# Order of loads, pooling steps, spatial gate and output adds in one decoder layer

### What is the reference?

```python
x_new = layer(x, c, prefix, ...)      # x: 2048 prompt rows of 1024 per core, and 16 sample rows
h = rmsnorm(x, norm_gain) * (1.0 + scale[:, None]) + shift[:, None]
a, ga, u, v, gb, ma, mb = jnp.split(h @ w_in, ...)     # widths 512 x5, 1024 x2
ya = pool_mixer(a, ...) * silu(ga)    # trailing means over 2/4/8/16 positions minus the token, then pool_w
u, v = gelu(u), layernorm(gelu(v))
yb = u * (tril(W_s) @ v + b) * silu(gb)                # in chunks of 128 positions
merged = sigmoid(ma) * (ya @ w_branch_a) + sigmoid(mb) * (yb @ w_branch_b)
y = rmsnorm(x + gate[:, None] * (merged @ w_out)) * final_gain
```

### Which lines change?

The x tiles 4 to 7, 8 to 11 and 12 to 15 are now started when w_a, w_v and x tile 11 have landed; before, tile 4 waited for the last shift weight and the rest for nothing of the kind. The 28 steps of the pooling are listed one by one: 20 behind u pieces, 4 among the gb pieces, 4 behind the first ga pieces. The spatial gate of group g stands with the gb pieces of group g. Pooling sums and the product of u and the spatial gate are written as scalar_tensor_tensor instead of tensor_tensor. Each output tile waits for the merged columns it reads, not for all. GpSimd does both residual adds and the root for a tile behind the adds of the next tile; the scale 1/D of the mean square moves into ScalarE's square.

```diff
+    pool_order = [(g, half) for g in range(4) for half in (1, 0)]
+    steps = [("pool", g, half, i) for g, half in pool_order for i in range(g + 2)]
     for g in range(4):
         for p in range(5):
-            order += [("u", g, p)]
-            if g > 0 and p < 4:
-                order += [("sgu", g - 1, p)]
-            if g > 1 and p == 4:
-                order += [("pool", g - 2, 1), ("pool", g - 2, 0)]
+            order += [("u", g, p)] + steps[:1]
+            steps = steps[1:]
     order += [("W", "ma1"), ("sgu", "s")]
     for g in range(4):
         for p in range(5):
-            order += [("gb", g, p)]
-            if g == 0 and p < 4:
-                order += [("sgu", 3, p)]
-            if g in (1, 2) and p == 0:
-                order += [("pool", g + 1, 1), ("pool", g + 1, 0)]
+            order += ([("sgu", g, p)] if p < 4 else steps[:1]) + [("gb", g, p)]
+            steps = steps[1:] if p == 4 else steps
         if g == 0:
             order += [("W", "mb1")]
     for g in range(4):
         for p in range(5):
-            order += [("ga", g, p)]
+            order += [("ga", g, p)] + steps[:1]
+            steps = steps[1:]
         if g == 0:
             order += [("W", "bab1")]
...
                 pe.wait_ge(s("pooled"), at("pooled", (g, 0)))
+                pe.wait_ge(s("pooled"), at("pooled", (g, 1)))
...
-                pe.wait_ge(s("merged"), at("merged", (7, 4)))
+                pe.wait_ge(s("merged"), at("merged", (7, next(p for p in range(5) if columns(t).stop <= PIECES[p][1]))))
...
+        def add(out, x, y):
+            return e.scalar_tensor_tensor(out, x, 1.0, y, ALU.mult, ALU.add)
+
+        def pool_step(g, half, i):
 
             w, L = WINDOWS[g], NS + half * 1024
-            steps = g + 1
-            src, n = apool[:, g, :], 0
-            for i in range(steps):
+            base = L - (w - (2 << (i - 1))) if i else 0
+            if i:
+                dve.wait_ge(s("p_step"), at("p_step", (g, half, i - 1)))
+            if i <= g:
                 far = 1 << i
-                c0 = L - (w - 2 * far)
-                dst = pt[i % 2]
+                c0, dst = L - (w - 2 * far), pt[i % 2]
                 if i == 0:
-                    if (g, half) != (0, 1):
-                        dve.wait_ge(s("pooled"), at("pooled", (g, "high") if half == 0 else (g - 1, 0)))
+                    if (g, half) != pool_order[0]:
+                        before = pool_order[pool_order.index((g, half)) - 1]
+                        dve.wait_ge(s("pooled"), at("pooled", before))
                     new, old = apool[:, g, c0:L + 1024], apool[:, g, c0 - 1:L + 1023]
                 else:
-                    dve.wait_ge(s("p_step"), at("p_step", (g, half, i - 1)))
+                    src = pt[(i - 1) % 2]
                     new, old = src[:, c0 - base:L + 1024 - base], src[:, c0 - far - base:L + 1024 - far - base]
-                e.tensor_tensor(dst[:, 0:L + 1024 - c0], new, old, ALU.add).then_inc(s("p_step"), up("p_step", (g, half, i)))
-                src, base = dst, c0
-            dve.wait_ge(s("p_step"), at("p_step", (g, half, steps - 1)))
+                add(dst[:, 0:L + 1024 - c0], new, old).then_inc(s("p_step"), up("p_step", (g, half, i)))
+                return
+            src = pt[g % 2]
             if half == 0:
                 e.tensor_tensor(src[:, 0:16], src[:, 0:16], small[:, K_INVC + g * 16:K_INVC + (g + 1) * 16], ALU.mult).then_inc(
                     s("p_first"), up("p_first", g))
                 dve.wait_ge(s("p_first"), at("p_first", g))
-            e.scalar_tensor_tensor(apool[:, g, L:L + 1024], apool[:, g, L:L + 1024], -float(w), src[:, 0:1024], ALU.mult, ALU.add).then_inc(
-                s("pooled"), up("pooled", (g, "high" if half else "low")))
+            ins = e.scalar_tensor_tensor(apool[:, g, L:L + 1024], apool[:, g, L:L + 1024], -float(w), src[:, 0:1024], ALU.mult, ALU.add)
             if half == 0:
                 dve.wait_ge(s("psum"), at("psum", 0))
-                e.scalar_tensor_tensor(apool[:, g, 0:NS], aT[:, g, 0:NS], 1.0 - w, psumT[:, g, :], ALU.mult, ALU.add).then_inc(
-                    s("pooled"), up("pooled", (g, 0)))
+                ins = e.scalar_tensor_tensor(apool[:, g, 0:NS], aT[:, g, 0:NS], 1.0 - w, psumT[:, g, :], ALU.mult, ALU.add)
+            ins.then_inc(s("pooled"), up("pooled", (g, half)))
...
-                e.tensor_tensor(ug[:, g, c0:c0 + 512], ug[:, g, c0:c0 + 512], s_mid[n % 2][:, :, :].rearrange("p i t -> p (i t)"), ALU.mult).then_inc(
-                    s("us"), up("us", (g, b)))
+                e.scalar_tensor_tensor(ug[:, g, c0:c0 + 512], ug[:, g, c0:c0 + 512], 1.0, s_mid[n % 2][:, :, :].rearrange("p i t -> p (i t)"),
+                                       ALU.mult, ALU.mult).then_inc(s("us"), up("us", (g, b)))
             elif stage == "pool":
-                g, half = at_
+                g, half, i = at_
                 dve.wait_ge(s("a"), at("a", (g, 4)))
                 dve.wait_ge(s("d_nv"), 32)
-                pool_half(g, half)
+                pool_step(g, half, i)
...
                     bk = full(("out", t, hh))
-                    if hh == 0 and n > 1:
-                        dve.wait_ge(s("x_new0"), at("x_new0", outs[n - 2]))
+                    if n > 1:
+                        dve.wait_ge(s("x_new"), at("x_new", (outs[n - 2], hh)))
                     gain = gate_s[0:P, half] if t == SAMPLE else gateB[0:P, half]
                     e.tensor_tensor(gt[0:P, :], bk[0:P, :], gain, ALU.mult).then_inc(s("gated"), up("gated", (t, hh)))
-                dve.wait_ge(s("gated"), at("gated", (t, 1)))
-                e.tensor_tensor(x_out[t][0:P, 512:D], x_out[t][0:P, 512:D], gt[0:P, :], ALU.add).then_inc(s("x_new1"), up("x_new1", t))
...
-        def root(key, var, plus, inv, done, P, by):
-
-            e.tensor_scalar(plus, var, by, EPS, ALU.mult, ALU.add).then_inc(s("eps"), up("eps", (done, key)))
-            pool.wait_ge(s("eps"), at("eps", (done, key)))
-            e.tensor_tensor(inv, plus, negh[0:P, :], ALU.pow).then_inc(s(done), up(done, key))
+        def root(inv, mean, sem, key):
+
+            e.tensor_scalar(inv, mean, EPS, 1.0, ALU.add, ALU.mult).then_inc(s("eps"), up("eps", (sem, key)))
+            pool.wait_ge(s("eps"), at("eps", (sem, key)))
+            e.tensor_tensor(inv, inv, negh[0:rows[key], :], ALU.pow).then_inc(s(sem), up(sem, key))
...
-                P, gt = rows[t], gated[(2 * outs.index(t)) % 4]
-                pool.wait_ge(s("gated"), at("gated", (t, 0)))
-                e.tensor_tensor(x_out[t][0:P, 0:512], x_out[t][0:P, 0:512], gt[0:P, :], ALU.add).then_inc(s("x_new0"), up("x_new0", t))
+                P, n = rows[t], outs.index(t)
+                for hh in range(2):
+                    half = slice(hh * 512, (hh + 1) * 512)
+                    pool.wait_ge(s("gated"), at("gated", (t, hh)))
+                    e.tensor_tensor(x_out[t][0:P, half], x_out[t][0:P, half], gated[(2 * n + hh) % 4][0:P, :], ALU.add).then_inc(
+                        s("x_new"), up("x_new", (t, hh)))
+
+            elif stage == "fin":
+                t = at_[0]
                 pool.wait_ge(s("yy"), at("yy", t))
-                root(t, ss2[0:P, t:t + 1], ms2[0:P, t:t + 1], r2[0:P, t:t + 1], "r2", P, 1.0 / D)
+                root(r2[0:rows[t], t:t + 1], ss2[0:rows[t], t:t + 1], "r2", t)
...
-                if t == 4:
-                    sp.wait_ge(s("d_shift1"), 16)
+                if t in (4, 8, 12):
+                    behind = {4: "d_a", 8: "d_v", 12: "d_x11"}[t]
+                    sp.wait_ge(s(behind), 16)
```

More of the change, by code:

```diff
@@ L182, in emit @@
     negh = const("negh", [128, 1], F32)
-    ss, ms, rr, ve, rstd, ss2, ms2, r2 = [const(n, [128, 17], F32) for n in ("ss", "ms", "rr", "ve", "rstd", "ss2", "ms2", "r2")]
+    ss, rr, rstd, ss2, r2 = [const(n, [128, 17], F32) for n in ("ss", "rr", "rstd", "ss2", "r2")]
     mv = const("mv", [128, 17, 2], F32)
@@ L515, in act_program @@
                     out = xn_s
-                e.activation(out[0:P, :], x_in[t][0:P, :], AF.Square, accum_out=ss[0:P, t:t + 1]).then_inc(s("xx"), up("xx", t))
+                e.activation(out[0:P, :], x_in[t][0:P, :], AF.Square, scale=D ** -0.5, accum_out=ss[0:P, t:t + 1]).then_inc(s("xx"), up("xx", t))
             elif stage == "E" and at_[0] != "s":
@@ L583, in act_program @@
                 P = rows[t]
-                act.wait_ge(s("x_new0"), at("x_new0", t))
-                act.wait_ge(s("x_new1"), at("x_new1", t))
+                act.wait_ge(s("x_new"), at("x_new", (t, 1)))
                 if t != 8:
                     act.wait_ge(s("yy"), at("yy", outs[outs.index(t) - 1]))
-                e.activation(jk[0:P, :], x_out[t][0:P, :], AF.Square, accum_out=ss2[0:P, t:t + 1]).then_inc(s("yy"), up("yy", t))
+                e.activation(jk[0:P, :], x_out[t][0:P, :], AF.Square, scale=D ** -0.5, accum_out=ss2[0:P, t:t + 1]).then_inc(s("yy"), up("yy", t))
     def dve_program(e):
```

(35 more changed lines are left out.)

### What did one profiled run look like?

One profiled execution on the slowest core, in us unless ns is written; L12 is line 12 of the kernel. 1 busy time (PEld: TensorE's weight loads), 2 busy tenths in 40 slices (PEclk: granted clock), 3 DMA queues, 4 the chain that ended last, 5 costly groups with the idle time before them and its releaser, 6 DMA issues.

```text
span 510.4 us, 7264 instructions; the slowest of 8 cores (506.7 to 510.4 us)
## 1 busy us (share of the span) xinstructions
PE 415.8 (81%) x2402; PEld 223.7 (44%) x2402; DVE 250.8 (49%) x359; ACT 146.3 (29%) x274; POOL 151.1 (30%) x205
## 2 busy tenths in 40 slices
PE   1211686959999949939999999999999998999940
PEld 1211333435466525515555555555555554444420
DVE  1102125654467999993432222222223232799996
ACT  3202563634323413212332222222221211222221
POOL 4200314343240038920012222222421212444442
PEclk9999869889999979978999999999999999999995
DMA  8999999907579006050004200000990002943233
GB/s 200 167 156 212 195 229 200 195 9 90 69 100 167 11 1 84 0 82 1 3 0 57 37 1 0 1 2 1 111 139 0 1 0 39 301 202 123 94 136 148
DMA packets 27990, 45.49 MB, mean 89 GB/s; under 512 B 1464, under 2 KB 21424, under 8 KB 27937
## 3 DMA queue, kind: packets, MB, share of 16 engines
q0 software_dynamic: 19792, 19.92, 29.7%
q1 hardware_dynamic: 8161, 25.10, 15.8%
HBM read 56.13 MB, written 9.27 MB: 128 GB/s over the span
## 4 chain that ended last, share of the span: by engine, by line
PE 63%; DVE 13%; DMA 12%; issue 6%; POOL 3%; ACT 1%; SPq 1%; DVEq 0%; POOLq 0%; ACTq 0%
PE pbk L351 34%; PE pbk L491 12%; DMA w_v<-w_in 10%; PE pbk L462 5%; DVE pt L613 5%; PE pbk L467 5%; PE pbk L402 4%; DMA xins<-xs 2%; DVE s_mid L726 1%; DVE st L685 1%; DVE xlo L785 1%; POOL rr L795 1%; DVE apool L620 1%; POOL rstd L795 1%; DVE gated L777 1%
## 5 line engine op out<-in xcount | busy, mean ns | idle before, releaser
L836 POOL TENSOR_TENSOR mergedT<-sma,smb 128x412 bf16<-128x412 bf16 (+1 forms) x40 | 38.6, 965 | 168.2 <-DVE smb L753 168.2
L750 DVE TENSOR_TENSOR sma<-pbk,sma 128x412 bf16<-128x412 f32 (+1 forms) x40 | 23.5, 588 | 115.5 <-PE pbk L462 115.5
L491 PE MATMUL pbk<-w_out,mergedT 128*128 128x512 bf16 (+1 forms) x272 | 60.8, 387 | 2.2 <-POOL mergedT L836 2.2
L351 PE MATMUL pbk<-hT,w_ma 128*128 128x412 bf16 (+1 forms) x320 | 62.4, 338 | 0.0
L351 PE MATMUL pbk<-hT,w_mb 128*128 128x412 bf16 (+1 forms) x320 | 62.4, 338 | 0.0
L578 ACT ACTIVATE sma<-pbk 128x412 bf16<-128x412 f32 (+1 forms) x40 | 20.6, 515 | 96.2 <-PE pbk L351 96.2
L491 PEld LDWEIGHTS pbk<-w_out,mergedT 128*128 128x128 bf16 (+1 forms) x272 | 26.7, 99 | 36.2 <-issue 5.7
L351 PEld LDWEIGHTS pbk<-hT,w_ma 128*128 128x128 bf16 x320 | 31.0, 98 | 25.5 <-issue 1.2
L351 PEld LDWEIGHTS pbk<-hT,w_mb 128*128 128x128 bf16 x320 | 31.2, 98 | 24.7
L828 POOL TENSOR_TENSOR ug<-ug,sgb 128x412 bf16<-128x412 bf16 (+1 forms) x20 | 28.4, 1446 | 42.7 <-DVE ug L720 41.0
L351 PE MATMUL pbk<-hT,w_a 128*128 128x412 bf16 (+1 forms) x160 | 29.9, 348 | 9.3 <-DMA w_a<-w_in 9.3
(11 more groups left out here) (127 smaller groups left out, 546.1 us busy)
## 6 DMA issues: line engine op xcount, KB each, us to landing
xin<-xp SPq DMA_DIRECT2D x8, 512.0 KB, 9.7
xhi<-xp SPq DMA_DIRECT2D x8, 512.0 KB, 25.7
xlo<-xp SPq DMA_DIRECT2D x8, 512.0 KB, 11.7
yp<-xhi SPq DMA_DIRECT2D x8, 512.0 KB, 2.7
yp<-xlo SPq DMA_DIRECT2D x8, 512.0 KB, 2.6
w_scale<-w_ada POOLq DMA_DIRECT2D x2, 1024.0 KB, 20.1
w_shift<-w_ada POOLq DMA_DIRECT2D x2, 1024.0 KB, 31.4
w_ma<-w_in POOLq DMA_DIRECT2D x2, 1024.0 KB, 17.2
```

The costliest lines, as they stand in the source:

```text
L351: ins = e.matmul(bk[:, 0:c1 - c0], w[:, k, j * 128:(j + 1) * 128], hT[:, k, c0:c1], start=k == 0, stop=k == 7)
L491: ins = e.matmul(bk[0:P, :], mergedT[:, k, columns(t)], slot_of[f"out{hh}"][:, k, :], start=k == 0, stop=k == 7)
L750: e.tensor_tensor(sma[n % 3][:, 0:w], bk[:, 0:w], sma[n % 3][:, 0:w], ALU.mult).then_inc(s("t1"), up("t1", (i, p)))
L836: e.tensor_tensor(mergedT[:, i, c0:c1], sma[n][:, 0:c1 - c0], smb[n][:, 0:c1 - c0], ALU.add).then_inc(s("merged"), up("merged", (i, p)))
```

### How fast was the old version?

| what | us |
|---|---|
| time, median of 3 runs | 512.04 |
| span of the profiled execution, slowest core | 510.4 |
| PE busy | 415.8 (81%) |
| DVE busy | 250.8 (49%) |
| POOL busy | 151.1 (30%) |
| ACT busy | 146.3 (29%) |
| w_a has arrived, its matmuls start | 50.1 |
| w_v has arrived, its matmuls start | 67.9 |
| the wait of TensorE for a bank in the ga stage ends | 228.5 |
| output matmuls, start and end | 430.4, 489.5 |

### What was predicted before the run?

It took the kernel as bound by transfers in the first 96 us, then by VectorE in the u, gb and ga stages and the output tiles. Middle -11, output -7, front -1: 512 to 493 us, 8 times in 10 between 483 and 505.

### What happened to the run time?

Change in run time: +0.95%.

The changed kernel took 516.2 us (515.42 to 517.14, 4 runs) beside 511.68 us for the kernel before on the same chip: a ratio of 1.0095, with a 95% interval of 1.0069 to 1.012. It is slower by 1%, a difference clear of the noise but within the 2% that the prediction gave a chance of 0.17, where 493 us was forecast.

A forecast was written before the change was run, and what follows sets the result against it.

The forecast's parts named there:

- The output stage, forecast at -5 us by its period: Output tiles: without VectorE's add, the period falls from 4.13 to 3.85 us, GpSimd's estimated load; -5 us over 17 tiles.
- The contention, sized at 0.25 us per tile: Output tiles: GpSimd's work, about 3.6 us free of contention, was taken as 3.85 us beside VectorE's final product.
- The rival put ahead of the result, mutual blocking: GpSimd and VectorE block each other on SBUF operands: output period 4.9 us, gb slowed 8 us, late x tiles 5 us; about 522 us.
- The start of the output matmuls, forecast at -3 us: Output: the output matmuls start earlier, which gives -3 us.
- The middle, forecast at -11 us: u, gb and ga stages: TensorE's waits of 6.4 and 7.7 us (14.1 us) go, some 3 us of new waiting comes.
- The 3 us for GpSimd's products: Middle: the spatial gate runs wholly beside GpSimd's gb products, so some 3 us of new waiting before ga can start.
- The front, forecast at -1 us: Front: w_a and w_v land some us earlier, but x tiles 8 to 11 start late and are awaited in the v stage; -1 us.
- The drain: End of the output: the second add in the drain costs +1 us.

### Why was the prediction wrong?

The main cause of the measured slowdown is the output stage: with both residual adds on GpSimd and the root of a tile behind the adds of the next, VectorE and GpSimd wait for each other in a ring, and an output tile takes 5.59 us instead of 4.13 us. Put alone into the kernel before, this part made it 1.045 times as long (534.2 against 511.5 us); with this part alone taken back out of the changed kernel, it took 0.973 times the kernel before (512.5 against 527.1 us, measured side by side). So the rest of the change is worth 2.7%, and the new output stage alone turned that into a loss.

**The output stage, forecast at -5 us by its period, is the step that failed.** The prediction took the period to be the load of the busiest engine: two adds of 1.27 us, a root of 0.55 us and small steps, 3.6 us, and 3.85 us with some contention. Each engine's load was read rightly, but the order in which the two programs stand was not followed. VectorE runs gating of t, final product of t-1, gating of t+1; GpSimd runs adds of t, root of t-1, adds of t+1. So the final product of t-1 waits for the root, the root stands behind the adds of t, and the adds of t+1 wait for a gating that stands behind the final product. Going round from the trace: 0.83 us from gating to adds, 2.57 to the root, 0.99 to the final product, 1.20 to the next gating, 5.59 us, none of it overlapped between the two engines. Moving VectorE's final product one tile later brought the period to 4.42 us; moving root and final product together left it at 5.60 us. Before the change no such ring bound: VectorE went through two gatings, its add and the final product in 4.13 us with no idle bracket, as these rows of its timeline show:

```profile
479.67 1.28 DVE L777 TENSOR_TENSOR gated<-pbk,gateB 128x512 f32<-128x512 f32 x2
...
481.05 1.63 DVE L779 TENSOR_TENSOR xlo<-xlo,gated 128x512 f32<-128x512 f32 x1
482.61 1.27 DVE L785 SCALAR_TENSOR_TENSOR xlo<-xlo,r,fg_bc 128x1024 f32<-128x1024 f32 x1
```

**The contention, sized at 0.25 us per tile, was sized too small for an open ring, and was not what made this kernel slow.** In the changed kernel adds and final product never meet: 2.49 and 1.28 us. Once they do, with the final product moved one tile later, the two adds take 3.47 us and the product 2.21 us. With the product taken off VectorE (put on ScalarE, with final_gain left out) the adds were back at about 2.5 us and the period at some 3.5 us. The rival put ahead of the result, mutual blocking with a period of 4.9 us, thus named a real cost, 0.99 us a tile, but not the one at work. Its 522 us lies near the 516 us measured by luck: the period was 5.59 us, not 4.9, and the slower gb stage and the late x tiles that it also counted came to little, as those stretches got 12.1 and 1.9 us shorter. The Trainium skill, SBUF — State Buffer, section "Who interferes with whom", says that a VectorE instruction with two SBUF inputs contends with a GpSimd instruction that reads SBUF, and one with at most one SBUF input outside VectorE's two-port modes doesn't. The traces agree on both: the product of two SBUF tiles went from 1.28 to 2.21 us, the gating with one input in a bank stayed at 0.69 us.

**The start of the output matmuls, forecast at -3 us, was right.** The merge and the step to the first output matmul became 2.4 us shorter. The first output tiles now wait only for the columns that they read, and TensorE's wait of 2.2 us for the last merged columns is gone.

**The middle, forecast at -11 us, was right in size, in part by luck.** The u, gb and ga stages took 99.4 instead of 111.5 us, -12.1 us. Both waits of TensorE went away, 6.4 us for the spatial gate's bank and 7.7 us in the ga stage. Of new waiting 3 us were forecast ahead of ga, for GpSimd's products; it was 5.6 us, before the first gb matmul and for another reason.

What made up for it was a term that the prediction did not have. The granted clock of the stretch rose from 0.92 to 0.97, and the same 571 matmuls kept TensorE busy for 93.8 instead of 97.0 us, 3.2 us less. In the kernel before, the clock was 0.50 for the 3.6 us behind the wait of 7.7 us (the lower level, 1.2 GHz) and 0.78 in the next 4 us, and it was 0.66 from 184 to 190 us, where the wait of 6.4 us ends; in the changed kernel there is only one such stretch, 0.50 for the 3.6 us behind the new wait.

The 3 us for GpSimd's products did not show as a wait of TensorE, though VectorE's product of u and the gate took up to 1.78 us beside them, with a median of 0.80. On the other side VectorE had less to do: the sums within pooling took 1.71 us (median) while many of them ran beside GpSimd's products, and 1.23 us where most of them now run, in the u stage with GpSimd idle. The new wait comes from VectorE's start; VectorE in the changed kernel:

```profile
152.09 1.23 DVE L595 SCALAR_TENSOR_TENSOR pt<-apool 128x1024 f32<-128x1024 bf16 x1 [5.60 <-DMA nvs<-vg]
...
179.65 0.65 DVE L716 SCALAR_TENSOR_TENSOR s_smp<-pbk,small,Bs 128x16 f32<-128x16 f32 x4
```

The first pooling step waited 5.60 us for the transfer out of the last normalised v rows (7.2 us from issue to landing), because the pooling's scratch lies on the same bytes. Before, spatial gate products stood ahead of the first step, which began at 166.4 us, and the transfer was long over. The steps then run one behind another until 179.65 us, where VectorE comes to the sample rows' gate, and the banks that TensorE needs next stand behind it. The other cores bear out that this late start is the whole of TensorE's wait: on the eight cores of this execution VectorE waited 3.8 to 5.8 us for the transfer, and TensorE's wait before the gb stage was the same on each core within 0.1 us. No run took the transfer's wait away.

**The front, forecast at -1 us, gave -1.9 us.** w_a was in use at 46.7 instead of 50.1 us and w_v at 64.0 instead of 67.9 us, but TensorE waited 32.4 us in all for normalised x tiles (29.3 us before), and about half of the lead was gone at the end of the front.

Summed up: -1.9 -12.1 -2.4 +20.8 is +4.4 us, the 514.8 against 510.4 us of the two profiled executions. The drain is within the last term: from the last gating to the end of the span it went from 10.1 to 10.9 us, as forecast at +1. Three of the four stretches came out near their forecasts; the output stage, forecast at -4 us with the drain, had the wrong sign and was off by some 25 us.

### What carries over to other kernels?

When work moves between two in-order engines, don't take the period of a loop from the load of each. Write the two programs side by side, draw for each item what it waits for on the other engine, and look for a way round: if the sum round it is over the greatest load, it is the period, and putting one consumer a step later helps only if what it waits for no longer stands behind the other's current work (4.42 us against 5.60 us here). Then ask what begins to overlap once the ring is open, since two engines on SBUF operands can take part of it back (here 0.99 us of the 2.1 us between the ring's 5.59 us and GpSimd's own 3.4 us).

An engine that is less busy in a stage that has become longer is the sign: the new waits are named in its idle brackets. And a wait of TensorE that goes away can be worth more than its length, since the slower clock behind it goes too (3.2 us on 8.5 us of waits here).

### What did the hardware show that was not expected?

GpSimd's add of 16 partitions by 512 took as long as that of 128 by 512: medians of 1.254 and 1.265 us in the kernel before with the output adds alone moved. The same holds for VectorE's final product, 1.27 us for 16 rows and 1.28 us for 128.

Taking a wait between the engines away made both of them slower at their work. With the root right behind its own adds, VectorE's final product ran beside the adds instead of behind them; the adds went from 2.49 to 3.48 us and the product from 1.28 to 2.21 us, and the cores were 2 us slower, not faster.
